# A two-block transformer kernel on one core: ScalarE copies a job's turned probabilities before, not after, the exponentials of the job three further on

## The chip, the cores and the metric

The kernel runs on one core of one Trainium2 chip. The metric is the device time of one execution in microseconds (us). The median of three runs of the kernel before is 2119.93 us; the three lie between 2114.59 and 2123.38 us.

## The reference, cut to what matters

Two transformer blocks are computed on 256 tokens of width 1024, all in float32. The first block has two layers; each has two SwiGLU feed-forward parts around a mixer. The mixer of its second layer is the three-branch attention (NSA) that the change touches; the rest of the program is not changed.

```
for each of 4 key groups g, 4 heads r in a group, branch in (compressed, selected, window):
    s = q @ k.T - slope[g, r] * distance          # masked where distance < 0
    p = exp(s - max) / sum(exp(s - max))
    o += sigmoid(gate[branch, g, r]) * (p @ v)
y = o @ w_out
```

With 256 tokens the selected branch holds all four 64-token blocks and the window of 512 holds all tokens, so both are causal attention over up to 256 keys; the compressed branch has 15 keys.

## The kernel before, in words

Weights come in 1 MB units on SyncE's queue. ScalarE (ACT) rounds each to a high part, VectorE (DVE) forms the low part, and TensorE (PE) makes three products per weight. Sub-layers follow one another in a Python list; each engine's program is written out by hand in the same order, and semaphores join them.

The attention is `nsa_pe`, `nsa_dve`, `nsa_act` and `nsa_pool`, one per engine, over 24 jobs (`nsa_jobs`): four groups of six. A job is one group, one tile of 128 queries (tt) and one branch (br), for four heads at once. The order in a group is (tt 0, br 1), (0, 2), (0, 0), (1, 0), (1, 1), (1, 2). Jobs of tile 0 in branches 1 and 2 have 128 keys, of tile 1 256, and jobs of branch 0 have 15. Each engine walks an index J:

- PE at J: the scores, where J opens a tile (J = 0 and 4 in each six); then it turns the probabilities of job J-3 (transposes, L2455), one 128-key block at a time, each into a slot, that is bank 4 or 5 in turn; slot n may be written when the content of slot n-2 has been copied out; then, at three J, a small product that turns a vector of the modulation (L2094), which takes a slot of its own; then, at fourteen J, a part of that vector's product with a 1 MB unit from memory (L2083); last the product of job J-4 with the values (L2480), which waits for the copies of that job.
- DVE at J: scores minus distances with the row minimum, four instructions (L1723; in branch 0 also L1729), which is what the exponentials of job J need; then the coefficients of job J-1 (L1743 to L1750), which wait for its exponentials; then the copy of the second 128-key block of job J-3, if it has one (L1757).
- GpSimd (POOL) scales the probabilities of a job by those coefficients (L848); PE's transposes of that job wait for it.
- ACT at J, before the change: the finished output of a tile, at two J in each six (L1138); the exponentials of job J (L1147, four instructions with row sums, or L1144, one, in branch 0); the copy of the first block of job J-3 out of its slot into `pT` (L1157); at J = 12 the first rounding of the attention's output (L908).

Every engine takes its instructions in the order of its program. The copy waits for two events of PE: that the transposes of the slot are done, and that the values' product of job J-5 has read the same half of `pT`. The core of the walk on ACT:

```
act.wait_ge(dve_s, t.at((tag, "bias", J)))        # then the exponentials of job J
...
i = J - 3
if i >= 2:
    act.wait_ge(pe_s, t.at((tag, "pv", i - 2)))
act.wait_ge(pe_s, t.at((tag, "slot", n)))
t.done(a.copy(pT[i % 2][0:w, 0, :], bank[4 + n % 2][0:w, :]), act_s, (tag, "evac", n))
```

On PE the same index decides who waits: `free_slot(n)` ahead of every transpose and of L2094 waits for the copy of slot n-2, and the values' product waits for `evac` of its job.

Of the kernel before, what the change touches and what calls it, by code (L numbers as in the profile page):

```python
# [12 lines left out]
P = 128  # L13
# [49 lines left out]
def trace(nc, t, io, out, stop):  # L63
    ctx = ExitStack()
    with ctx:
# [3 lines left out]
        def sem(name):  # L69
            return ctx.enter_context(nc.semaphore(name))  # L70
# [26 lines left out]
        bank = [bank_all[:, i, :] for i in range(8)]  # L97
# [29 lines left out]
        pe_s = sem("pe_s")  # L127
        dve_s = sem("dve_s")
        act_s = sem("act_s")
# [11 lines left out]
        for name in ("c", "c_2", "c_ctx_2", "ada_b", "kv_ada_b", "ada_b_2", "norm_g", "kv_norm_g", "norm1_g_2", "norm2_g_2",  # L141
                     "a_conv", "cmp_pos", "diff_subln_2"):
            n = int(np.prod(io[name].shape)) // P
# [180 lines left out]
        def unit_part(s, tag, n, q):  # L324

            return (w_used, s["u"] + n + 1) if q else (pe_s, t.at((tag, "pu", n)))
# [20 lines left out]
        nsa_slot = {x: n for n, x in enumerate(nsa_slots)}  # L347
# [239 lines left out]
        def n_stat(J, f):  # L587
            o = J % 8 * 32 + f * 4
            return w2[:, :, :].rearrange("p k d -> p (k d)")[:, o:o + R]

        def nsa_probs(J):

            g, tt, br, _ = nsa_jobs[J]
            if br == 0:
                return mid[:, 5120 + 64 * tt:5184 + 64 * tt].rearrange("p (r s) -> p r s", r=R)
            return probs[2 * tt + br - 1]
# [7 lines left out]
        def o_bank(K):  # L604
            return bank[6][:, 0:256]
# [4 lines left out]
        pT = [mid[:, o:o + 1024].rearrange("p (k n) -> p k n", k=2) for o in (10240, 4096)]  # L610
# [253 lines left out]
        def _(act):  # L864
            a = nc.scalar

            def split(n, i=None, per=0):

                if i is None and n >= n_units:
                    return  # L870
                s = n % RING
                k = 0 if i is None else i * per
                act.wait_ge(w_landed[s], 16 * (n // RING + 1) + (0 if i is None else i * (16 * per // RING)))
                if n >= RING or i is not None:

                    act.wait_ge(w_used, n - RING + 1 + k)
                a.copy(w_hi[:, s, :], stage[:, s, :]).then_inc(hi_done, 1)  # L877

            def mid_split(s, j, i=None, first=False):

                T = s["Td"]
                o = s["slots"]
                slot = j % RING
                c = 2 * j * T if i is None else i * (2 * RING * T) + 2 * j * T
                k = 0 if i is None else i * RING
                u = s["u"] + s["units"] + j
                if s["T"] == 512 and s["kind"] == "ffn" and j == 0 and i is None:
                    act.wait_ge(pe_s, t.at((f"s{s['n']}", "freed")))
                    act.wait_ge(mid_done, s["c"] + 2)
                elif s["T"] == 512 and s["kind"] == "ffn" and j == 1:  # L890
                    act.wait_ge(w_used, u - 1)
                    act.wait_ge(mid_done, s["c"] + 2 * s["bsteps"])
                elif s["T"] == 512 and j == 0 and i is None:
                    act.wait_ge(w_used, u)
                elif j >= RING or i is not None:
                    act.wait_ge(w_used, u - RING + 1 + k)
                if s["kind"] == "diff" and j == 0:
                    act.wait_ge(act_s, t.at((f"s{s['n']}", "evo", 1)))
                elif s["kind"] == "nsa":
                    act.wait_ge(act_s, t.at((f"s{s['n']}", "o", 2 * j + 1)))  # L900
                elif s["kind"] == "gqa" and j == 0:
                    act.wait_ge(act_s, t.at((f"s{s['n']}", "evO", 1)))
                elif s["kind"] not in ("ffn", "conv"):
                    act.wait_ge(act_s, t.at((f"s{s['n']}", "o")))
                elif i is None:

                    act.wait_ge(mid_done, s["c"] + (2 * j + 2 if j < RING else 2 * s["bsteps"]))
                a.copy(h_hi[:, o + slot * 2 * T:o + (slot + 1) * 2 * T], mid[:, bass.ds(c, 2 * T)]).then_inc(mhi_done, 1)  # L908
# [210 lines left out]
            def nsa_act(s, tag):  # L1119
                u = s["u"]  # L1120
                act.wait_ge(dve_s, t.at("q_scale"))
                for n in range(4):
                    split(u + n + AHEAD)
                    for q in range(2):
                        act.wait_ge(*unit_part(s, tag, n, q))
                        t.done(a.activation(qT[:, 2 * n + q, :], bank[2 * (n % 2) + q][:, 0:256], ACT.Copy,
                                            scale=q_scale[:, 2 * n + q:2 * n + q + 1]), act_s, (tag, "ev", n, q))
                split(u + 4 + AHEAD)
                act.wait_ge(w_used, u + 5)
                t.done(a.activation(gsig[:, :, :], bank[0][:, 0:96].rearrange("p (t c) -> p t c", t=2), ACT.Exp, scale=-1.0), act_s, (tag, "gexp"))  # L1130
                jobs = nsa_jobs
                for J in range(len(jobs) + 5):
                    if J - 5 in nsa_closes:
                        K = nsa_closes[J - 5]
                        g, tt = K // 2, K % 2
                        act.wait_ge(pe_s, t.at((tag, "pv", J - 5)))
                        o = mid[:, 0:2048].rearrange("p (c t) -> p c t", c=KC)[:, 2 * g:2 * g + 2, tt * P:(tt + 1) * P]
                        t.done(a.copy(o, o_bank(K).rearrange("p (c q) -> p c q", c=2)), act_s, (tag, "o", K))  # L1138
                    if J < len(jobs):
                        g, tt, br, nk = jobs[J]  # L1140
                        pr = nsa_probs(J)
                        act.wait_ge(dve_s, t.at((tag, "bias", J)))
                        if br == 0:
                            ins = a.activation(pr[:, :, 0:nk], pr[:, :, 0:nk], ACT.Exp, scale=-1.0)  # L1144
                        else:
                            for r in range(R):
                                ins = a.activation(pr[:, r, 0:nk], pr[:, r, 0:nk], ACT.Exp, scale=-1.0,  # L1147
                                                   bias=n_stat(J, 0)[:, r:r + 1], accum_out=n_stat(J, 1)[:, r:r + 1])
                        t.done(ins, act_s, (tag, "exp", J))
                    if 0 <= J - 3 < len(jobs):  # L1150
                        i = J - 3
                        w = min(P, jobs[i][3])
                        n = nsa_slot["t", i, 0]
                        if i >= 2:
                            act.wait_ge(pe_s, t.at((tag, "pv", i - 2)))
                        act.wait_ge(pe_s, t.at((tag, "slot", n)))
                        t.done(a.copy(pT[i % 2][0:w, 0, :], bank[4 + n % 2][0:w, :]), act_s, (tag, "evac", n))  # L1157
                    if J == 12:
                        mid_split(s, 0)

# [144 lines left out]
            for si, s in enumerate(subs):  # L1305
                tag = f"s{si}"
# [28 lines left out]
                elif s["kind"] == "conv":  # L1335
                    for j in range(4):
                        for q in range(3):
                            split(u + 3 * j + q + 2)
                    mid_split(s, 0)
                elif s["kind"] == "kv":  # L1340
                    kv_act(s, tag)
                    continue
                elif s["kind"] == "nsa":
                    nsa_act(s, tag)
                elif s["kind"] in ("diff", "gqa"):
                    wide_act(s, tag)
# [1425 lines left out]
```

## Time and profile before

| what | value |
|---|---|
| median of 3 runs | 2119.93 us |
| profiled execution, its own time | 2112.27 us |
| its span, first to last instruction | 2110.5 us |
| mean granted TensorE clock | 0.988 |
| busy share PE, DVE, ACT, POOL | 96%, 65%, 45%, 4% |
| attention jobs, first scores to last values' product | about 831 to 920 us of the span |

A profiled execution gives the durations; the runs' median is what a prediction is held against. Line numbers (L1157) are those of the kernel. Times in rows count from the start of the span. A row of the timeline has the start, the busy time, the engine, the line, the operation with its shapes, and in brackets the idle time just before it with what ended it. PE's rows overlap, because matmuls are pipelined: the next group often begins a little before the last one's busy time is over. Each transpose or product in float32 can show more than one instruction.

### The profile page before, as it was taken

What the parts mean: (1) busy time and instruction counts of PE and PEld (TensorE: products, weight loads), DVE (VectorE), ACT (ScalarE), POOL (GpSimd) and SP (SyncE); (2) the same over time, 40 slices, a digit from 0 to 9 for tenths busy, and PEclk for the clock granted to TensorE, in tenths of its full rate; (3) what the DMA queues carried; (4) which work ended last, traced back from release to release, by engine and by line L of the source; (5) the groups of instructions that cost most, each with busy time, mean ns of one, the idle gap of its engine ahead of it and who ended that gap; (6) DMA issues with size and microseconds to landing.
All of it is one profiled execution on the core that took longest, in us unless ns stands there. A gap on an engine that the chain in (4) does not pass through costs nothing.

```text
span 2110.5 us, 33633 instructions
## 1 busy us (share of the span) xinstructions
PE 2035.4 (96%) x13545; PEld 1800.8 (85%) x13545; DVE 1377.2 (65%) x1934; ACT 941.2 (45%) x1420; POOL 93.8 (4%) x126
## 2 busy tenths in 40 slices
PE   5999999999899999899999999999999999999999
PEld 3998898998799987459988998688888888978997
DVE  3768798777776786557766764957546334856444
ACT  4344535344543445554355445943222323664343
POOL 2000000000100000310001000010000001100000
PEclk8999999999999999999999999999999999999999
DMA  9797877888768885547855321024444222416553
GB/s 343 262 317 280 299 262 263 302 279 310 240 240 279 299 289 188 183 162 261 294 174 181 98 84 61 1 101 140 148 151 159 99 99 72 140 53 209 182 179 116
DMA packets 246617, 411.38 MB, mean 195 GB/s; under 512 B 10236, under 2 KB 191957, under 8 KB 246485
## 3 DMA queue, kind: packets, MB, share of 16 engines
q1 hardware_dynamic: 245888, 409.31, 56.7%
q8 instruction: 93, 1.52, 0.3%
q14 instruction: 39, 0.32, 0.0%
q10 hardware_dynamic: 597, 0.23, 0.0%
HBM read 408.47 MB, written 1.05 MB: 194 GB/s over the span
## 4 chain that ended last, share of the span: by engine, by line
PE 80%; DVE 10%; ACT 5%; DMA 2%; issue 2%; SPq 0%; POOL 0%; DVEq 0%; ACTq 0%
PE bank L2254 20%; PE bank L2151 14%; PE bank L2153 14%; PE bank L2152 14%; PE bank L2331 2%; PE bank L2333 2%; PE bank L2332 2%; DVE w_lo L1382 2%; DVE gate_b L1438 1%; DMA stage<-in_ffn_w_in 1%; PE bank L2107 1%; ACT w_hi L877 1%; PE bank L2502 1%; PE bank L2206 1%; DVE mid L1544 1%
## 5 line engine op out<-in xcount | busy, mean ns | idle before, releaser
L1382 DVE TENSOR_TENSOR w_lo<-stage,w_hi 128x2048 fp32r<-128x2048 f32 x255 | 582.8, 2292 | 428.0 <-ACT w_hi L877 427.8
L877 ACT CAST w_hi<-stage 128x2048 fp32r<-128x2048 f32 x255 | 485.7, 1906 | 633.5 <-PE bank L2254 208.2
L2151 PE MATMUL bank<-h_hi,w_hi 128*128 128x256 f32 (+1 forms) x2336 | 698.2, 299 | 1.1 <-ACT mid L1098 1.1
L2153 PE MATMUL bank<-h_hi,w_lo 128*128 128x256 f32 (+1 forms) x2336 | 695.2, 298 | 0.0
L2152 PE MATMUL bank<-h_lo,w_hi 128*128 128x256 f32 (+1 forms) x2336 | 695.2, 298 | 0.0
L2151 PEld LDWEIGHTS bank<-h_hi,w_hi 128*128 128x128 f32 x2336 | 447.3, 191 | 14.8 <-issue 2.1
L2153 PEld LDWEIGHTS bank<-h_hi,w_lo 128*128 128x128 f32 x2336 | 447.2, 191 | 12.6
L2152 PEld LDWEIGHTS bank<-h_lo,w_hi 128*128 128x128 f32 x2336 | 447.4, 192 | 12.3
L2254 PE MATMUL bank<-w_hi,h_hi 128*128 128x512 f32 x776 | 243.6, 391 | 1.9 <-DVE mid L2019 1.3
L2254 PE MATMUL bank<-w_lo,h_hi 128*128 128x512 f32 x776 | 242.4, 389 | 0.0
L2254 PE MATMUL bank<-w_hi,h_lo 128*128 128x512 f32 x776 | 242.3, 389 | 0.0
L1438 DVE SCALAR_TENSOR_TENSOR gate_b<-ada,cond,gate_b 128x1024 f32<-128x1024 f32 x182 | 231.7, 1283 | 5.8 <-DVE gate_b L1438 0.5
L2254 PEld LDWEIGHTS bank<-w_hi,h_lo 128*128 128x128 f32 x776 | 145.7, 188 | 30.5
L2254 PEld LDWEIGHTS bank<-w_lo,h_hi 128*128 128x128 f32 x776 | 145.7, 188 | 30.4
L2254 PEld LDWEIGHTS bank<-w_hi,h_hi 128*128 128x128 f32 x776 | 144.2, 188 | 31.9 <-DVE mid L2019 1.7
L2331 PE MATMUL bank<-w_hi,h_hi 128*128 128x256 f32 (+1 forms) x552 | 158.9, 288 | 5.2 <-DVE mid L1667 4.7
L2332 PE MATMUL bank<-w_lo,h_hi 128*128 128x256 f32 (+1 forms) x552 | 156.9, 284 | 0.0
L2333 PE MATMUL bank<-w_hi,h_lo 128*128 128x256 f32 (+1 forms) x552 | 156.8, 284 | 0.0
L1325 ACT ACTIVATE silu_t<-bank 128x256 f32<-128x256 f32 (+1 forms) x132 | 53.7, 418 | 208.0 <-PE bank L2153 193.5
L1950 DVE TENSOR_TENSOR mid<-silu_t,bank 128x256 f32 (+3 forms) x132 | 60.3, 463 | 95.2 <-PE bank L2153 94.0
L2331 PEld LDWEIGHTS bank<-w_hi,h_hi 128*128 128x128 f32 x552 | 106.8, 193 | 6.6 <-issue 5.8
L2332 PEld LDWEIGHTS bank<-w_lo,h_hi 128*128 128x128 f32 x552 | 106.8, 194 | 0.2 <-issue 0.2
(266 smaller groups left out, 1961.1 us busy)
## 6 DMA issues: line engine op xcount, KB each, us to landing
ada<-in_ada_w SPq DMA_DIRECT2D x114, 1024.0 KB, 5.8
stage<-in_ffn_w_in SPq DMA_DIRECT2D x88, 1024.0 KB, 9.3
stage<-in_ffn_w_out SPq DMA_DIRECT2D x44, 1024.0 KB, 5.1
stage<-in_ffn_w_gu SPq DMA_DIRECT2D x44, 1024.0 KB, 5.1
stage<-in_ffn_w_down SPq DMA_DIRECT2D x22, 1024.0 KB, 5.0
stage<-in_a_w_in SPq DMA_DIRECT2D x12, 1024.0 KB, 7.3
stage<-in_diff_w_in SPq DMA_DIRECT2D x12, 1024.0 KB, 5.2
ada<-in_kv_ada_w SPq DMA_DIRECT2D x8, 1024.0 KB, 5.8
```

The costliest lines, as they stand in the source:

```text
L877: a.copy(w_hi[:, s, :], stage[:, s, :]).then_inc(hi_done, 1)
L1325: a.activation(silu_t[:, q, 0:T], bank[up_bank(s, j, i) + q][:, 0:T], ACT.Silu).then_inc(silu_done, 1)
L1382: v.tensor_tensor(w_lo[:, s, :], stage[:, s, :], w_hi[:, s, :].bitcast(F32), ALU.subtract).then_inc(lo_done, 1)
L1438: ins = v.scalar_tensor_tensor(out=acc[c], in0=w, scalar=cond[:, b, kk, c:c + 1], in1=acc[c], op0=ALU.mult, op1=ALU.add)
L1950: v.tensor_tensor(mid[:, bass.ds(o, T)], silu_t[:, q, 0:T], bank[up_bank(s, j, i) + 2 + q][:, 0:T], ALU.mult).then_inc(mid_done, 1)
L2151: m.matmul(dst[:, 0:T], wh, h_hi[:, h0:h0 + T], start=(k == ks[0]), stop=False)
L2152: m.matmul(dst[:, 0:T], wh, h_lo[:, h0:h0 + T], start=False, stop=False)
L2153: ins = m.matmul(dst[:, 0:T], wl, h_hi[:, h0:h0 + T], start=False, stop=(k == ks[-1]))
L2254: ins = m.matmul(y_bank(T, tt, h)[:, :], a_[:, r:r + P], w_[:, slot, kc * D + h * 512:kc * D + (h + 1) * 512], start=first and n == 0, sto ...
L2331: m.matmul(dst, h_hi[:, r], w_hi[:, slot, c], start=(k == ks[0]), stop=False)
L2332: m.matmul(dst, h_hi[:, r], w_lo[:, slot, c], start=False, stop=False)
L2333: ins = m.matmul(dst, h_lo[:, r], w_hi[:, slot, c], start=False, stop=(k == ks[-1]))
```

## The change

In `nsa_act` the block that copies the first 128 keys of job J-3 out of its slot is moved ahead of the exponentials of job J. Its waits move with it. Nothing is added or taken away; no other engine's program is changed.

```diff
                         t.done(a.copy(o, o_bank(K).rearrange("p (c q) -> p c q", c=2)), act_s, (tag, "o", K))
+                    if 0 <= J - 3 < len(jobs):
+                        i = J - 3
+                        w = min(P, jobs[i][3])
+                        n = nsa_slot["t", i, 0]
+                        if i >= 2:
+                            act.wait_ge(pe_s, t.at((tag, "pv", i - 2)))
+                        act.wait_ge(pe_s, t.at((tag, "slot", n)))
+                        t.done(a.copy(pT[i % 2][0:w, 0, :], bank[4 + n % 2][0:w, :]), act_s, (tag, "evac", n))
                     if J < len(jobs):
                         g, tt, br, nk = jobs[J]
...
                         t.done(ins, act_s, (tag, "exp", J))
-                    if 0 <= J - 3 < len(jobs):
-                        i = J - 3
-                        w = min(P, jobs[i][3])
-                        n = nsa_slot["t", i, 0]
-                        if i >= 2:
-                            act.wait_ge(pe_s, t.at((tag, "pv", i - 2)))
-                        act.wait_ge(pe_s, t.at((tag, "slot", n)))
-                        t.done(a.copy(pT[i % 2][0:w, 0, :], bank[4 + n % 2][0:w, :]), act_s, (tag, "evac", n))
                     if J == 12:
                         mid_split(s, 0)
```

## Rows read from the trace of the kernel before

**Rows 1.** Who waited on PE, 831 to 920 us: total us, times, longest.

```profile
PE bank L2094 <- ACT mid L1157: 4.1, 3, 2.1
PE bank L2480 <- ACT mid L1157: 3.4, 4, 1.2
...
PE bank L2083 <- DMA ada<-in_ada_w: 0.2, 1, 0.2
```

**Rows 2.** Who waited on PE, 920 to 1110 us, the longest.

```profile
PE bank L2206 <- DVE mid L1528: 3.8, 3, 2.1
```

**Rows 3.** Timeline of PE: values' products, transposes and L2094, with waits.

```profile
842.24 0.66 PE L2455 MATMUL bank<-ident,gate_b 128*128 128x128 f32 x4
...
846.03 0.65 PE L2480 MATMUL bank<-mid 128*64 128x256 f32 x4 [0.71 <-ACT mid L1157]
...
849.21 0.61 PE L2455 MATMUL bank<-ident,mid 128*15 128x128 f32 x4
...
851.33 1.16 PE L2455 MATMUL bank<-ident,diag 128*128 128x128 f32 x8
854.11 1.05 PE L2094 MATMUL bank<-sel,ada_row 128*128 128x4 f32 x8 [1.63 <-ACT mid L1157]
...
868.31 0.65 PE L2480 MATMUL bank<-mid 128*64 128x256 f32 x4 [0.74 <-ACT mid L1157]
...
876.90 1.87 PE L2094 MATMUL bank<-sel,ada_row 128*128 128x4 f32 x8 [2.15 <-ACT mid L1157]
...
897.59 1.12 PE L2455 MATMUL bank<-ident,diag 128*128 128x128 f32 x4 [0.83 <-ACT mid L1157]
...
915.01 0.65 PE L2480 MATMUL bank<-mid 15*64 15x256 f32 x4 [1.24 <-ACT mid L1157]
```

**Rows 4.** Timeline of ACT, 843 to 859 us: first exponentials of a job, copies.

```profile
843.43 0.51 ACT L1147 ACTIVATE diag<-diag,w 128x256 f32<-128x256 f32 x1 [1.39 <-DVE w L1723]
...
849.66 0.40 ACT L1147 ACTIVATE gate_b<-gate_b,w 128x128 f32<-128x128 f32 x1 [1.24 <-DVE w L1723]
...
851.22 0.56 ACT L1157 COPY mid<-bank 15x512 f32<-15x512 f32 x1
851.68 0.36 ACT L1138 COPY mid<-bank 128x256 f32<-128x256 f32 x1
851.95 0.40 ACT L1147 ACTIVATE gate_b<-gate_b,w 128x128 f32<-128x128 f32 x1
...
853.50 0.56 ACT L1157 COPY mid<-bank 128x512 f32<-128x512 f32 x1
853.96 0.25 ACT L1144 ACTIVATE mid<-mid 128x60 f32<-128x60 f32 x1
858.13 0.59 ACT L1157 COPY mid<-bank 128x512 f32<-128x512 f32 x1 [3.92 <-PE bank L2455]
```

**Rows 5.** Timeline of the last jobs, 907 to 920 us, of PE, ACT and POOL.

```profile
909.06 0.66 PE L2455 MATMUL bank<-ident,gate_b 128*128 128x128 f32 x4
...
917.19 1.09 PE L2455 MATMUL bank<-ident,silu_t 128*128 128x128 f32 x8
...
909.97 0.51 ACT L1147 ACTIVATE diag<-diag,w 128x256 f32<-128x256 f32 x1 [2.34 <-DVE w L1723]
...
911.96 0.57 ACT L1157 COPY mid<-bank 128x512 f32<-128x512 f32 x1
...
915.20 1.89 POOL L848 TENSOR_TENSOR silu_t<-silu_t,w 128x1024 f32<-128x1024 f32 x1 [0.55 <-DVE w L1750]
```

**Rows 6.** Stretches: length, busy PE, PEld, DVE, ACT, POOL, granted clock, DMA share, GB/s.

```profile
856.00:860.00 4.00, 4.00 (x24) 2.45 (x20) 1.00 (x9) 0.59 (x1) 1.04 (x1) 0.57 0.65 202
...
876.50:883.50 7.00, 6.60 (x28) 3.84 (x28) 2.32 (x15) 1.09 (x3) 1.04 (x1) 0.52 0.16 65
...
897.50:900.50 3.00, 2.91 (x13) 0.93 (x14) 1.99 (x13) 2.56 (x12) 1.39 (x2) 0.50 0.06 25
```

**Rows 7.** Timeline of DVE: the row sum that waits for job 8's exponentials.

```profile
860.24 0.21 DVE L1743 TENSOR_REDUCE w<-mid 128x4 f32<-128x60 f32 x1
```

## The prediction

> **What bounds the kernel now.** I read three views in turn: who waits on PE, the timelines of PE, ACT, DVE and POOL through the attention jobs, and the granted clock by stretch. PE is busy almost throughout, so what counts is where it stands still. Between 831 and 920 us nearly all that waiting is for one ACT instruction, the copy L1157: 4.1 us of the small products L2094, 3.4 us of the values' products, and once 0.83 us of transposes, 8.3 us in all; the one DMA wait is 0.2 us [rows 1, 3]. So ACT's order is the limit there, although ACT has room. Behind the jobs the longest waits of the next sub-layer are for DVE, 3.8 us in three, and none for a DMA is among those I read [rows 2]; a gain made in the jobs should reach the end.
>
> **The change part by part.** The same 24 copies, at the same length, stand one place earlier: a copy no longer waits for the exponentials of its own J, and those now wait for the copy. No DMA, and nothing on SP's or POOL's queue, is moved. Two things are to be priced at each place: the exponentials that no longer lie ahead of a copy, and the copy that now lies ahead of them.
>
> *First wait (job 1's copy).* The transposes end at 842.24 + 0.66 = 842.90, but the copy stands behind job 4's exponentials, which begin at 843.43, and PE waits 0.71 us until 846.03 [rows 3, 4]. After the change ACT copies at 842.90; it takes 0.46 (853.50 to 853.96), and job 4's exponentials begin on time. PE gains 0.71 us.
>
> *Second wait (first L2094).* PE arrives 0.71 us sooner. Job 3's transposes then end at 849.21 + 0.61 - 0.71 = 849.11; its copy takes ACT to about 849.6, where job 6's exponentials begin, as before (849.66) [rows 3, 4]. These take 1.56 (to 851.22), the output copy 0.27 (851.68 to 851.95), and then comes job 4's copy, with 0.61 from its start to PE's (853.50 to 854.11): 849.6 + 1.56 + 0.27 + 0.61 = 852.04 instead of 854.11. In short, the chain loses job 7's exponentials (1.56) and the earlier copy (0.46): 2.0 us, the 0.71 included. PE would have been ready at 854.11 - 1.63 - 0.71 = 851.77, so 0.3 us of waiting remains.
>
> *Third and fourth waits.* The pattern repeats six jobs later. The 0.74 at 868.31 goes. The 2.15 at 876.90 is the same chain with the same two pieces taken out, plus the rounding at J = 12 which stays: 2.0 us for both, and 0.74 + 2.15 - 2.0 = 0.9 remains [rows 3].
>
> *Fifth wait.* In the third group the transposes at 897.59 waited 0.83. They wait for job 15's copy, which now comes before job 18's exponentials; but the last L2094 waits for job 17's copy, and both sets of exponentials (jobs 18 and 19) still lie ahead of that one, the first now behind a copy of 0.46. I keep 0.83 - 0.46 = 0.4 us; the bounds are 0 and 0.83.
>
> *The tail.* Behind the last scores the end is set by a chain over ACT, DVE and POOL, not by PE: job 23's scaling ends at 915.20 + 1.89 = 917.09 and its transposes begin at 917.19 [rows 5]. So the 1.24 at 915.01 [rows 3], and the 0.7 that is left of L2480's 3.4 [rows 1], are worth nothing: behind the copy, the scaling is late next. That chain gets longer: job 19's transposes end at 909.06 + 0.66 = 909.72, the copy then takes 0.46, and job 22's exponentials begin at about 910.2 instead of 909.97. Loss 0.2 us. Job 23's already stood behind a copy, job 19's (911.96), and now stand behind job 20's: no change.
>
> *Exponentials elsewhere.* In the branch with 15 keys they are held much longer. Job 8's, at 853.96, will wait for job 5's copy at 858.13, about 4 us later [rows 4]. DVE sums them only at 860.24, because it is behind its own work [rows 7]: the shift of all by 2 us changes both alike, and some 860.24 - 858.13 - 0.46 - 0.25 = 1.4 us of cover is left. I cost this at nothing; if the cover is gone, the delay passes over DVE and POOL to PE three jobs later.
>
> *Sum at the clock of before:* 2.0 + 2.0 + 0.4 - 0.2 = 4.2 us. Bounds: all 8.3 us of waiting gone; or the rival that ends slower, below.
>
> *The clock.* In three stretches TensorE was granted mostly 1.2 GHz instead of 2.4: 856 to 860 (0.57), 876.5 to 883.5 (0.52) and 897.5 to 900.5 (0.50) [rows 6]. Each lies just behind a wait for a copy: 1.63, 2.15 and 0.83 us. Busy time times the missing clock gives 4.00 x 0.43 = 1.7, 6.60 x 0.48 = 3.2 and 2.91 x 0.50 = 1.5, together 6.3 us at most. After the change the waits ahead of them are 0.3, 0.9 and about 0.4. The waits of 0.71 and 0.74 were not followed by a fall, the 0.83 was; so I take the first and third stretch as regained, 3.2 us, and the second as kept. It is the least certain term: the wait of 1.24 at 915.01 was not followed by a fall either, so waiting alone does not decide. Ends: 0 and 6.3 us; a new fall elsewhere would make it negative by some 1.5, the smallest of the three.
> The Trainium skill, page "TensorE: Matmul & The Clock Gate", section "HAM oscillation — how this bites in real kernels", says that an engine that halts between bursts of matmuls is throttled, and begins the next burst at the low clock. By that rule, with the waits cut, all three stretches would come back, 4.2 + 6.3 = 10.5 us; the trace agrees at three waits and not at the 1.24.
>
> Together 4.2 + 3.2 = 7.4 us. The profiled execution took 2112.27 us, so it would take 2104.9. The median of the runs, 2119.93, is 7.7 us above it and outside the profile; taken from the median the forecast is **2112.5 us**. The runs differ by 4 to 5 us from their median, and 0.5% (10.6 us) is about what a measurement of this kernel can tell from no change.
>
> **The rivals.**
> *All the clock comes back.* 10.5 us, 2109.4. For it: each stretch starts behind a wait on this copy. Against: the second keeps 0.9 us of wait.
> *The waits go and the clock does not follow.* 4.2 us, 2115.7; with one more fall of 1.5, 2117.2. For it: the 1.24 without a fall shows that rows of one run don't settle when it falls.
> *The gain stays in the jobs.* A later sub-layer waits for weights instead, or the scaling (POOL) binds in each tile as it does in the tail; 2119.9. Against: the DMA wait of 0.2 and no DMA in the waits behind [rows 1, 2]; POOL's scaling is close only at the end [rows 5].
> *Slower: the copy holds the exponentials.* ScalarE stands at a copy whose transposes are late while its exponentials are ready. Place: jobs 8, 14 and 20. Price: job 8's exponentials are held 858.13 + 0.46 - 853.96 = 4.6 us [rows 4]; with the like hold in two more groups at the most 13.9, less the 4.2: 9.7 us, 2129.6. It decides only from the point where the hold outlasts DVE's own arrival, 860.24 [rows 7], and there 1.4 us is left; so only what exceeds that cover counts, if PE comes late by more than it. Where that excess is half of the price, 13.9 / 2 - 4.2 = 2.8 us are lost, 2122.7.
> The Trainium skill, page "TensorE: Matmul & The Clock Gate", its table of figures, calls ScalarE's queue a strict FIFO, so nothing behind a waiting copy can pass. By that rule the hold is certain, not its price; the trace agrees: the copy at 858.13 stood 3.92 us and nothing of ACT ran meanwhile.
> That the change does not do what it says is no rival: ACT's instructions run in the order of its program in every row read.
>
> **How the numbers follow.** Chances: the forecast 0.45, its own range 2109.5 to 2116; all clock back 0.15; no clock back 0.22; gain lost 0.10; slower 0.08. The range for 8 in 10 takes the first three cases, most of the lost gain, and the half-width of the runs: from 2109.4 less some 3 to 2119.9 plus 1, that is 2106 to 2121. Faster by over 0.5% is below 2109.3: half of the second case and a fifth of the first, 0.16. Slower by over 0.5% is above 2130.5, past the full price of the slower rival, 0.02 with what I have not seen. Within 0.5%: 0.82.
>
> **What would show it.** In the profile after: PE's waits for L1157 fall from 8.3 to about 2 us; L2094 waits 0.3, 0.9 and about 0.5; the values' products no longer wait for L1157; in the last job PE's transposes wait for POOL. ACT's exponentials wait behind copies that wait for PE. The first scores to the last values' product take 4 to 7 us less, with one low stretch instead of three. I am wrong if L2094 waits as long as before, if DVE's coefficients (L1743 to L1750) wait for ACT by several us, or if the low-clock stretches are as many and as long as before.

## The result, and the profile after

The first measurement beside the kernel before gave 2105.3 us, the median of three runs (2101.74 to 2105.9), against 2119.93; the ratio is 0.9932 [0.9908, 0.9957], so 0.7% faster. That is 14.6 us where 7.4 were forecast, and lies below the range of 2106 to 2121. The profiled executions are closer together: 2112.27 us before (an execution that is not one of the three), 2105.3 us after, spans of 2110.5 and 2103.6 us, 6.9 us apart. Which of the two differences is the change's is the main question of the experiments.

Who waited on PE in the jobs, kernel after, to be set beside [rows 1] (total us, times, longest; the copy's line is now L1146, the exponentials' L1155 and L1152):

```profile
PE bank L2094 <- ACT mid L1146: 2.1, 3, 0.9
PE bank L2455 <- POOL diag L848: 1.5, 1, 1.5
PE bank L2439 <- ACT gsig L1130: 0.4, 1, 0.4
PE bank L2455 <- POOL gate_b L848: 0.2, 1, 0.2
```

The 8.3 us of waiting for the copy have become 2.1, all at L2094. The values' products (L2480) don't wait for the copy any more, and a wait for POOL has come in, once. The timeline of PE has the places that answer to [rows 3], with the jobs' first L2083 ahead of them and the last scores (L2439) in their place:

```profile
835.30 3.64 PE L2083 MATMUL bank<-ada,cond 128*32 128x512 f32 x16
...
844.54 0.65 PE L2480 MATMUL bank<-mid 128*64 128x256 f32 x4
...
851.33 1.05 PE L2094 MATMUL bank<-sel,ada_row 128*128 128x4 f32 x8 [0.40 <-ACT mid L1146]
...
863.14 0.65 PE L2480 MATMUL bank<-mid 128*64 128x256 f32 x4
...
870.46 1.05 PE L2094 MATMUL bank<-sel,ada_row 128*128 128x4 f32 x8 [0.93 <-ACT mid L1146]
...
886.58 1.09 PE L2455 MATMUL bank<-ident,diag 128*128 128x128 f32 x8
...
891.09 1.06 PE L2094 MATMUL bank<-sel,ada_row 128*128 128x4 f32 x8 [0.73 <-ACT mid L1146]
...
895.69 1.99 PE L2439 MATMUL bank<-mid 64*128 64x512 f32 x8
...
903.56 1.29 PE L2455 MATMUL bank<-ident,diag 128*128 128x128 f32 x8 [1.48 <-POOL diag L848]
...
905.99 1.97 PE L2455 MATMUL bank<-ident,silu_t 128*128 128x128 f32 x8
...
911.36 0.73 PE L2254 MATMUL bank<-w_hi,h_hi 128*128 128x512 f32 x2
```

In the kernel before the first L2083, the last scores and the first product of the output projection (L2254) stand at:

```profile
835.70 3.64 PE L2083 MATMUL bank<-ada,cond 128*32 128x512 f32 x16
...
907.14 1.99 PE L2439 MATMUL bank<-mid 64*128 64x512 f32 x8
...
920.24 0.73 PE L2254 MATMUL bank<-w_hi,h_hi 128*128 128x512 f32 x2
```

Three L2094 wait 0.40, 0.93 and 0.73 us where 1.63, 2.15 and 0.29 (4.1 in all) stood. The second L2094 runs in 1.05 us; before it needed 1.87, at the low clock. From the first L2083 to the first L2254 it takes 76.1 us (835.30 to 911.36) where it took 84.5 (835.70 to 920.24): 8.5 us less for the attention. On ACT, beside [rows 4], the copy of job 4 now stands ahead of the exponentials of job 7, and those of job 8 behind a copy that waits:

```profile
848.42 0.57 ACT L1146 COPY mid<-bank 15x512 f32<-15x512 f32 x1 [0.87 <-PE bank L2455]
848.90 0.40 ACT L1155 ACTIVATE gate_b<-gate_b,w 128x128 f32<-128x128 f32 x1
...
850.46 0.34 ACT L1138 COPY mid<-bank 128x256 f32<-128x256 f32 x1
850.71 0.57 ACT L1146 COPY mid<-bank 128x512 f32<-128x512 f32 x1
851.18 0.40 ACT L1155 ACTIVATE gate_b<-gate_b,w 128x128 f32<-128x128 f32 x1
...
854.64 0.58 ACT L1146 COPY mid<-bank 128x512 f32<-128x512 f32 x1 [1.81 <-PE bank L2455]
855.12 0.26 ACT L1152 ACTIVATE mid<-mid 128x60 f32<-128x60 f32 x1
```

The granted clock, in the stretches of [rows 6] and in one at the end of the jobs (length, busy PE, PEld, DVE, ACT, POOL, clock, DMA share, GB/s):

```profile
856.00:860.00 4.00, 4.00 (x28) 1.68 (x28) 1.21 (x10) 1.11 (x3) 0.28 (x1) 1.00 0.77 254
876.50:883.50 7.00, 7.00 (x49) 2.70 (x45) 4.10 (x23) 4.59 (x17) 1.22 (x2) 1.00 0.59 205
897.50:900.50 3.00, 3.00 (x24) 1.27 (x24) 2.90 (x17) 2.14 (x8) 0.28 (x1) 1.00 0.00 0
904.50:911.50 7.00, 6.90 (x31) 3.73 (x30) 1.38 (x2) 1.00 (x3) 1.44 (x1) 0.53 0.01 2
```

All three low stretches are gone, and a new one follows the wait for POOL. (Another stretch, of 10 us at 0.50, opens the jobs at about 829 us in both traces, and all the other traces of this study have one like it; the change doesn't touch it.) Further on the clock falls where it did not fall before, and this is where 8.5 us of gain become 6.9 at the end of the span:

```profile
1360.00:1370.00 10.00, 10.00 (x46) 9.02 (x45) 4.32 (x4) 7.96 (x10) 0.00 (x0) 0.74 0.01 2
1900.00:1910.00 10.00, 7.18 (x46) 5.13 (x45) 7.53 (x21) 8.28 (x18) 2.62 (x2) 0.83 0.59 213
```

In the trace before, the stretches of 10 us from 1350 to 1380 and from 1900 to 1920 all have a granted clock of 1.00. Nothing of the change is there, and the second profile of the kernel before, shown below, has a fall between 1370 and 1380 too.

### The profile page after: what moved, and what is told of

Its sections match the earlier page's. It is cut to its first block, busy times and chain, and to the rows that moved or that the text cites. A ratio compares the mean times of both kernels' runs of the same rounds, so it can differ in the third digit from the quotient of the medians.

```text
span 2103.6 us, 33633 instructions
## 1 busy us (share of the span) xinstructions
PE 2034.4 (97%) x13545; PEld 1801.8 (86%) x13545; DVE 1375.6 (65%) x1934; ACT 941.0 (45%) x1420; POOL 93.8 (4%) x126
## 3 DMA queue, kind: packets, MB, share of 16 engines
HBM read 408.47 MB, written 1.05 MB: 195 GB/s over the span
## 4 chain that ended last, share of the span: by engine, by line
PE 81%; DVE 9%; ACT 5%; DMA 2%; issue 2%; SPq 0%; POOL 0%; DVEq 0%; ACTq 0%
PE bank L2254 20%; PE bank L2151 14%; PE bank L2153 14%; PE bank L2152 14%; PE bank L2331 2%; PE bank L2333 2%; PE bank L2332 2%; DVE w_lo L1382 2%; DVE gate_b L1438 1%; DMA stage<-in_ffn_w_in 1%; PE bank L2107 1%; ACT w_hi L877 1%; PE bank L2502 1%; PE bank L2206 1%; DVE mid L1544 1%
## 5 line engine op out<-in xcount | busy, mean ns | idle before, releaser
L2151 PEld LDWEIGHTS bank<-h_hi,w_hi 128*128 128x128 f32 x2336 | 447.3, 191 | 14.6 <-issue 2.1
L2254 PE MATMUL bank<-w_hi,h_hi 128*128 128x512 f32 x776 | 244.0, 392 | 1.9 <-DVE mid L2019 1.3
L2254 PE MATMUL bank<-w_lo,h_hi 128*128 128x512 f32 x776 | 242.4, 389 | 0.0
L2254 PE MATMUL bank<-w_hi,h_lo 128*128 128x512 f32 x776 | 242.2, 389 | 0.0
L2254 PEld LDWEIGHTS bank<-w_lo,h_hi 128*128 128x128 f32 x776 | 145.8, 188 | 30.5
L2254 PEld LDWEIGHTS bank<-w_hi,h_hi 128*128 128x128 f32 x776 | 144.4, 188 | 32.1 <-DVE mid L2019 1.7
L2254 PEld LDWEIGHTS bank<-w_hi,h_lo 128*128 128x128 f32 x776 | 145.7, 188 | 30.5
```

Source lines behind the costliest of these rows:

```text
L2151: m.matmul(dst[:, 0:T], wh, h_hi[:, h0:h0 + T], start=(k == ks[0]), stop=False)
L2254: ins = m.matmul(y_bank(T, tt, h)[:, :], a_[:, r:r + P], w_[:, slot, kc * D + h * 512:kc * D + (h + 1) * 512], start=first and n == 0, sto ...
```

## The experiments

Theory A was that the gain is made of two terms, waits on ACT's copy and the clock that falls behind such waits, 7 to 9 us together, and that the first 14.6 us came from three runs on each side. Theory B was that the profiled execution before was untypically good, and the gain really is near 15. All kernels were timed beside the kernel before, which so came to 77 runs; the changed kernel came to 20. The last column is worked out: one straight line of time over mean granted clock, with one slope for all kernels and a level for each, read at a clock of 0.985. The slope is 1.46 us for 0.001 of clock. The three first runs of before have no clock on record and are not in the table; those of the changed kernel are.

| kernel | runs | mean us | lowest to highest | mean clock | us at clock 0.985 |
|---|---|---|---|---|---|
| before | 77 | 2117.8 | 2111.2 to 2125.0 | 0.9841 | 2116.5 |
| changed | 20 | 2108.6 | 2101.7 to 2115.1 | 0.9872 | 2111.9 |
| chain_only | 6 | 2109.9 | 2108.0 to 2111.3 | 0.9880 | 2114.3 |
| rest_only | 12 | 2116.5 | 2113.6 to 2120.8 | 0.9846 | 2115.9 |
| tail_old | 12 | 2108.9 | 2097.8 to 2114.2 | 0.9873 | 2112.1 |
| before_filled | 10 | 2111.9 | 2106.9 to 2118.2 | 0.9871 | 2115.0 |
| after_filled | 10 | 2106.7 | 2103.0 to 2114.6 | 0.9872 | 2110.0 |
| round_late | 6 | 2107.4 | 2104.7 to 2109.6 | 0.9873 | 2110.8 |
| all_three | 6 | 2101.7 | 2098.1 to 2106.0 | 0.9902 | 2109.3 |

A single run lies about 1.4 us off its line, so a level is known to about 0.3 us (before) to 1.1 us (six runs), at 95%. The slope isn't the same for every kernel: the runs of before alone give 1.26, those of the changed kernel 1.75.

**The same two kernels again.** No edit.

> The changed kernel once more, in five rounds beside the kernel before. Theory A: the true gain is what the two profiles show inside the attention, some 8 to 9 us less what the clock takes elsewhere, so 7 to 9 us faster, and the 14.6 us between the two medians of three runs was made large by the spread of the runs of before. Theory B: the profiled execution of before was a lucky one and its usual execution has more low-clock stretches than the profile shows; then the gain stays at 13 to 16 us. Both: PE's waits for the copy near 2 us, last values' product some 8 us earlier after the first scores.

> The kernel before against itself: ratio 1.000 within 0.002. Theory A: its new profile shows a span near 2110 us and the same three low-clock stretches at the waits of 1.6, 2.2 and 0.8 us. Theory B: a span of 2115 us or more with more or longer low-clock stretches than the first profile had.

> The changed kernel again on the chip of the one above, to set them side by side. Over its 12 runs so far it took 2108.9 us in the mean, at a mean granted clock of 0.9873, against 2117.6 at 0.9842 of the kernel before: 7 to 9 us faster is expected again, and a run at 0.991 near 2102, one at 0.984 near 2114.

Measured: the changed kernel 2111.53 us, median of nine, ratio 0.9966 [0.9951, 0.9980]; and 2108.43, median of eight on another occasion, ratio 0.9952 [0.9937, 0.9966]. The kernel before against itself 1.0004 [0.9994, 1.0015]. Over all runs the means are 9.1 us apart (2117.8 and 2108.6), 0.43%; by the spread of the runs this is 7.3 to 10.9 us at 95%. So A has the size; but B is right that the first profile was a good execution: 2112.27 us at a mean clock of 0.988, where the 77 runs have 0.9841, and only 3 of the 77 took as little. The second profile of before took 2116.39 us (its span 2114.7) at 0.984. Three stretches of it in the jobs, and three outside:

```profile
859.50:863.50 4.00, 4.00 (x24) 2.40 (x20) 1.41 (x11) 0.70 (x2) 0.92 (x1) 0.59 0.70 219
880.00:887.00 7.00, 6.67 (x30) 3.86 (x32) 2.65 (x17) 1.09 (x4) 1.04 (x1) 0.55 0.15 59
900.50:904.00 3.50, 2.93 (x14) 0.93 (x14) 2.40 (x13) 3.05 (x13) 1.88 (x2) 0.59 0.11 46
...
320.00:330.00 10.00, 10.00 (x38) 8.06 (x37) 9.33 (x8) 2.62 (x3) 0.00 (x0) 0.83 0.91 307
590.00:605.00 15.00, 12.85 (x100) 10.56 (x99) 7.94 (x19) 4.35 (x5) 0.00 (x0) 0.89 0.30 87
1370.00:1380.00 10.00, 7.46 (x39) 6.90 (x40) 5.03 (x9) 8.48 (x14) 0.00 (x0) 0.83 0.01 2
```

In the jobs these are the three falls of [rows 6] again, behind the same three waits, which are the same to 0.1 us (4.1, 3.4 and 0.8 in all); they stand 3 to 4 us later because the jobs begin 3.4 us later. The three stretches outside have a granted clock of 1.00 in the first profile. So what the usual execution of before loses to the clock beyond the first profile lies, in this one, outside the jobs. The five profiles of the two kernels, by PE's rows (us; "jobs" is first L2083 to first L2254, "end" is last scores to first L2254):

| profile | time | clock | first L2083 | last scores | first L2254 | jobs | end |
|---|---|---|---|---|---|---|---|
| before, first | 2112.27 | 0.988 | 835.70 | 907.14 | 920.24 | 84.5 | 13.1 |
| before, second | 2116.39 | 0.984 | 839.08 | 910.79 | 923.89 | 84.8 | 13.1 |
| changed, first | 2105.30 | 0.988 | 835.30 | 895.69 | 911.36 | 76.1 | 15.7 |
| changed, second | 2107.76 | 0.987 | 838.03 | 898.64 | 914.38 | 76.4 | 15.7 |
| changed, third | 2109.96 | 0.987 | 836.23 | 900.38 | 916.11 | 79.9 | 15.7 |

In the jobs the change gains 7.3 us in the mean of these profiles (84.7 to 77.4). The third of the changed kernel gains less because two falls are back, behind L2094's waits of 0.92 and 0.73 us:

```profile
875.00:880.00 5.00, 5.00 (x30) 2.09 (x24) 2.28 (x15) 0.89 (x4) 0.52 (x2) 0.66 0.53 163
895.00:900.00 5.00, 5.00 (x29) 2.22 (x30) 1.32 (x15) 0.74 (x2) 0.75 (x2) 0.66 0.87 311
```

Whether the other 1.8 of the 9.1 us lie in the jobs of executions that were not profiled, or outside, is not shown. The runs of the changed kernel follow the clock as well: among the nine the shortest, 2102.13 us, has 0.991 and the longest, 2115.06, 0.984; among the eight, where this was expected, 2104.21 us has 0.990 and 2112.45 has 0.984. What separates runs of one kernel is mostly the clock.

**Which of the copies counts.** In chain_only the copy goes ahead at four J only; rest_only has the other twenty.

Against the changed kernel the block ahead of the exponentials gets a condition, and the block that was moved stands again behind them for the other J (rest_only has the two conditions the other way round):

```diff
-                    if 0 <= J - 3 < len(jobs):
+                    if 0 <= J - 3 < len(jobs) and J in (7, 13, 18, 20):
...
                         t.done(ins, act_s, (tag, "exp", J))
+                    if 0 <= J - 3 < len(jobs) and not (J in (7, 13, 18, 20)):
...
```

> The copy goes ahead of the exponentials only at J = 7, 13, 18 and 20, the copies that the small products L2094 and the transposes at 897.59 waited for. Theory A: L2094's waits lose one set of exponentials (1.56 us) each at the first two; the waits of the values' products, 0.7 each, stay; 3.5 us less in the jobs at equal clock, and if the clock follows the waits some 3 to 5 us more, 6 to 8 us in all. Rival: every copy counts alike, then 4 of 24 moves bring little, 1 to 2 us.

> The other 20 copies go ahead, those at J = 7, 13, 18 and 20 stay behind. Theory A: the waits of the values' products (0.71, 0.74, 0.74, 1.24) go, but L2094 takes most of it back, since its copy still stands behind a set of exponentials; L2094 gains only the earlier copy, 0.46 us each time: about 1 us in all, the long waits of L2094 grow to 2.0 to 2.6 us and the low-clock stretches behind them stay. Rival: the 20 moves bring their share, 3 us or more.

Measured: chain_only 2110.52 us, ratio 0.9966 [0.9953, 0.9978]; rest_only 2115.86, ratio 0.9996 [0.9986, 1.0006]. Who waited on PE, chain_only (the copy that stays behind is L1165; L2102 is the small product, L2488 the values' product, L2463 the transposes):

```profile
PE bank L2488 <- ACT mid L1165: 3.4, 4, 1.3
PE bank L2102 <- ACT mid L1146: 1.4, 3, 0.6
PE bank L2463 <- ACT mid L1165: 1.4, 1, 1.4
```

and rest_only:

```profile
PE bank L2102 <- ACT mid L1165: 4.4, 2, 2.5
PE bank L2463 <- POOL diag L848: 1.5, 1, 1.5
PE bank L2463 <- ACT mid L1165: 0.8, 1, 0.8
```

Twenty of the 24 moves bring about 1 us, which the ratio can't tell from nothing: the values' products stop waiting and the small products wait longer by nearly as much, 4.4 us in two. The four moves that take a set of exponentials out of the way of L2094 bring 7 to 8 us. At equal clock they bring 2.2 us (2116.5 - 2114.3), less than the 3.5 expected. The 1.3 us between are about what a new wait takes, that of job 17's transposes for a copy that stays behind; in the timeline of PE, chain_only:

```profile
892.58 1.06 PE L2463 MATMUL bank<-ident,silu_t 128*128 128x128 f32 x8 [1.37 <-ACT mid L1165]
```

The rest of their gain is, by the line, the clock (0.9880 against 0.9841).

**The end of the jobs.** From J = 22 the old order stands.

```diff
-                    if 0 <= J - 3 < len(jobs):
+                    if 0 <= J - 3 < len(jobs) and J < 22:
...
                         t.done(ins, act_s, (tag, "exp", J))
+                    if 0 <= J - 3 < len(jobs) and not (J < 22):
...
```

> The change everywhere but at J = 22 and later, where the copy stands behind the exponentials as before. The theory of the tail: behind the last scores the chain over ACT, DVE and POOL sets the end; so PE's two waits for the copy (0.7 and 1.2) come back and nothing is lost by it, and from the last scores to the last values' product it is 0.2 us shorter at equal clock; against the kernel before some 7 to 9 us faster, as the full change. Rival: the copies of the last jobs are worth their waits, 2 us; then this one is 2 us slower than the full change.

Measured: 2111.3 us, ratio 0.9960 [0.9942, 0.9977]; at equal clock 2112.1 beside 2111.9 of the full change. Its waits on PE:

```profile
PE bank L2102 <- ACT mid L1146: 2.1, 3, 0.9
PE bank L2488 <- ACT mid L1165: 2.0, 2, 1.2
```

The 2.0 us of waiting at the last values' products are back, and cost nothing that these runs can tell; the 0.2 us that the old order should gain is too small for the spread. Where the clock holds, the waits have nothing behind them: chain_only has this order at the end too, at a granted clock of 1.00 from 901 to 915, and from the last scores to the transposes of job 23 it took 10.05 us (901.73 to 911.78), as before. In the profile of tail_old the clock fell behind the wait of 1.2 us, and the same piece took 11.32 us (901.47 to 912.79):

```profile
909.50:917.00 7.50, 7.50 (x36) 4.75 (x36) 1.38 (x2) 1.81 (x4) 1.90 (x1) 0.54 0.01 2
```

**The clock alone.** PE gets something to do while it waits; ACT's order stays that of before.

```diff
                         n = nsa_slot["v", nsa_vec[J - 1][0], 0]
+                        pe.wait_ge(ada_rowed, rowed(rv(s["v"] + nsa_vec[J - 1][0])))
+                        for _ in range({7: 10, 13: 14, 20: 0}[J]):
+                            m.transpose(bank[7][:, 0:P], ident[:, :], ident[:, :])
                         free_slot(n)
```

> The kernel before, with 10 and 14 transposes of the unit matrix into an idle bank ahead of the first and the second L2094, where PE otherwise stands still for 1.6 and 2.2 us: the waits stay as long to the clock of the wall, but PE works in them. Theory of the clock: the low-clock stretches behind those two waits go, mean granted clock up by 0.001 to 0.002, 2 to 4 us faster than before, with ACT's order as before. Rival: the falls come by chance or from something else, then no gain, or up to 0.5 us lost where the transposes outlast a wait.

Measured: 2111.41 us, ratio 0.9975 [0.9959, 0.9991], mean clock 0.9871 against 0.9841. The timeline of PE and the stretch behind, before_filled (L2461 is the filling):

```profile
852.79 1.25 PE L2461 MATMUL bank<-ident 128*128 128x128 f32 x10
854.58 1.06 PE L2094 MATMUL bank<-sel,ada_row 128*128 128x4 f32 x8 [0.53 <-ACT mid L1157]
...
873.49 1.69 PE L2461 MATMUL bank<-ident 128*128 128x128 f32 x14
875.80 1.06 PE L2094 MATMUL bank<-sel,ada_row 128*128 128x4 f32 x8 [0.62 <-ACT mid L1157]
```

```profile
857.00:862.00 5.00, 5.00 (x40) 2.64 (x40) 1.92 (x14) 1.52 (x4) 0.81 (x2) 1.00 0.68 219
878.00:884.00 6.00, 6.00 (x42) 2.54 (x40) 3.25 (x19) 1.80 (x4) 1.02 (x2) 1.00 0.55 175
905.00:922.00 17.00, 15.01 (x71) 8.84 (x68) 4.98 (x20) 9.32 (x27) 4.08 (x3) 0.70 0.00 1
```

L2094 still waits for ACT's copy at both places, yet the kernel is 5.9 us faster in the mean, for 24 transposes whose result nobody reads. At equal clock its level is 1.5 us below that of before (2115.0 and 2116.5), so most of it, by the line, is clock; the 1.5 are not explained. [rows 6] give the two stretches that are gone a price of 1.7 + 3.2 = 4.9 us. This is the experiment that shows that the standing still, by way of the clock, has a price of its own: ACT's order is as before, the two stretches are at full clock, and the runs are shorter. The profile alone wouldn't show it, since this execution took 2114.02 us, more than the kernel's mean. The third row also shows that the clock can fall elsewhere instead: this execution has a long low stretch at the end of the jobs, behind the two waits of 0.7 and 1.3 us that both profiles of before passed at full clock.

**The new low stretch.** The same filling in the changed kernel, where PE waits for POOL.

```diff
+                        if J >= 25:
+                            pe.wait_ge(dve_s, t.at(("half", s["pv"])))
+                            for _ in range({25: 9, 26: 4}[J]):
+                                m.transpose(bank[7][:, 0:P], ident[:, :], ident[:, :])
                         pe.wait_ge(pool_s, t.at((tag, "scaled", i)))
```

> The changed kernel, with 9 and 4 transposes of the unit matrix ahead of the turning of the last two jobs, where PE waits for POOL (1.5 and 0.5 us). Theory of the clock: the new low-clock stretch at the end of the jobs goes, 2 to 3 us faster than the changed kernel where that had it. Rival: it stays, because what falls there is set by something else; then the time is the changed kernel's within 1 us.

Measured: 2105.32 us, ratio to before 0.9952 [0.9939, 0.9965]; in the mean 1.9 us below the changed kernel. In its profile the end of the jobs runs at full clock (L2459 are the transposes, L2484 the values' products):

```profile
902.34 1.09 PE L2459 MATMUL bank<-ident,diag 128*128 128x128 f32 x8 [0.17 <-POOL diag L848]
...
904.78 1.09 PE L2459 MATMUL bank<-ident,silu_t 128*128 128x128 f32 x8 [0.18 <-POOL silu_t L848]
905.80 2.10 PE L2484 MATMUL bank<-mid 128*64 128x256 f32 x16
```

where the changed kernel's transposes of the last job took 1.97 us at the low clock. The mean clock of its runs is not higher, 0.9872: its two longest, 2111.28 and 2114.6 us, have 0.985 and 0.983. So the stretch is gone in the profile, and the 2 us are not beyond the spread of the runs. The profiles say more than the runs here: from the last scores to the first L2254 it took 13.4 us in both profiles with this filling (after_filled and all_three), and 15.6 to 15.7 in all five that have the wait of 1.5 us for POOL unfilled (three of the changed kernel, rest_only, round_late). Behind this wait the clock fell every time.

**A shorter chain, and all together.** round_late puts the rounding from J = 12 to J = 14 on ACT and from 14 to 16 on DVE; all_three has this, the filling at the end, and 2, 3 and 4 transposes ahead of the three L2094.

```diff
-                    if J == 12:
+                    if J == 14:
                         mid_split(s, 0)
...
+                        for _ in range({7: 2, 13: 3, 20: 4}[J]):
+                            m.transpose(bank[7][:, 0:P], ident[:, :], ident[:, :])
                         free_slot(n)
```

> The changed kernel with the first rounding of the attention's output two J later on ACT and DVE (J = 14 and 16): it stood on the chain to the second L2094, 0.5 us of that wait of 0.9. Theory of the chain: the second L2094 waits 0.4 instead of 0.9 and the jobs are 0.5 us shorter. Rival: something else is as late there, then no change; a loss if DVE's later rounding holds its queue.

> The changed kernel with the later rounding, the transposes ahead of the last two jobs, and 2, 3 and 4 transposes of the unit matrix ahead of the three L2094, which wait 0.4, 0.4 and 0.7 us. If the terms add: about 1 us for the rounding and 2 us for the clock, 3 us faster than the changed kernel, 11 to 13 us faster than before, mean granted clock 0.988 or more in nearly all its runs. Rival: what is left of the spread in the clock comes from other parts of the program; then this is the changed kernel with filled last jobs, within 1 us.

Measured: round_late 2108.17 us, ratio 0.9955 [0.9941, 0.9970]; L2094's waits are 1.5 us in place of 2.1, so the 0.5 us was there, and the time is 1.2 us below the changed kernel in the mean, inside the spread. all_three 2100.98 us, ratio 0.9927 [0.9910, 0.9943], its six runs at clocks of 0.988 to 0.992: 6.9 us below the changed kernel in the mean, more than the 3 expected, and the best version of this study. From 840 to 915 us its granted clock is 1.00 throughout.

## Why the prediction was wrong, point by point

*What bounds the kernel* held: PE's waits for one copy in ACT's order. 8.3 us went to 2.1, and the loss of a set of exponentials ahead of L2094 carries the change (chain_only against rest_only).

*The five waits.* Forecast for the three L2094: 0.3, 0.9 and about 0.5 left; measured 0.40, 0.93 and 0.73. The 0.71, the 0.74 and the 0.83 went as forecast. The reading that L2094 takes back what a values' product gains was right too: rest_only.

*The tail.* POOL's scaling became what PE waits for, 1.48 us, as forecast, though at job 22's transposes and not the last job's. From the last scores to the transposes of job 23 it took 10.05 us before (907.14 to 917.19) and 10.30 after (895.69 to 905.99): 0.2 us longer, the size forecast. The term left out the fall of the clock behind that wait: from the last scores to the first L2254 it is 13.1 us in both profiles of before and 15.7 in all three of the changed kernel, a loss of 2.6 us where 0.2 was put.

*The held exponentials.* Job 8's ended at 855.12 + 0.26 = 855.38 and DVE's row sum began at 856.32, 0.9 us of cover where 1.4 was forecast. No wait on PE came of it, so the slower rival did not decide.

*The sum at equal clock.* Forecast 4.2 us; the levels in the table are 4.6 us apart (2116.5 and 2111.9), or 3.7 to 5.2 with the two kernels' own slopes.

*The clock* is the term of the sum that failed. I took 3.2 us: the first and third stretch regained, the second kept. In two profiles of the changed kernel all three are gone, in the third two short ones are there, and in all three a new one of 7 us follows the wait for POOL. The sum counted no new fall, and the bound named for one was 1.5 us. In size, the mean clock rises by 0.0031 between the 77 runs of before and the 20 of the changed kernel, which at 1.46 us for 0.001 is 4.5 us, known to about 1.5. With the 4.6 us of the levels this makes the 9.1 between the means, but by the way the line is drawn, so it is no check of the split. Against 9.1 us, known to about 1.8, the 7.4 are a fifth too small, which is hardly beyond the noise.

*The median as a base.* The median of the three runs stood 7.7 us above the profile, and I called this gap "outside the profile". By the line 5.7 us of it are clock ((0.988 - 0.9841) x 1460), and about 2 come from a median of three that stands above the mean of the 77. In the second profile of before that clock is lost outside the jobs, where the change has no hold; so nothing on record says that the change could win it back.

*The range* failed by its allowance for the runs, "less some 3". The result lies 7.2 us below the forecast: 2.2 because 2119.93 stands above the mean of the 77 runs, 1.7 because the gain of the means is 9.1 and not 7.4, and 3.3 because 2105.3, a median of three runs with clocks of 0.988, 0.991 and 0.989, stands below the mean of the 20 (clock 0.9872). The two medians erred in opposite directions, by 5.5 us together; these and the 9.1 are the 14.6. That they did so is chance, not mechanism.

*The rule on bursts.* The Trainium skill, page "TensorE: Matmul & The Clock Gate", section "HAM oscillation — how this bites in real kernels", would, as I read it, have all the stretches come back with the waits. The Trainium skill's example in that section has waits for DMA of 3 to 5 us; those in the jobs here are at most 2.2. The runs agree with its direction (before_filled: 5.9 us for work put into two waits). How far all three come back they don't settle: with waits of 0.4 to 0.93 us left at L2094, they did in two profiles of the changed kernel and not in the third.

What stays open: behind which of the short waits the clock falls in a given execution. Behind the waits of 1.63, 2.15 and 0.83 it fell in both profiles of before, and behind the wait of 1.5 for POOL in all five that have it. Behind L2094's 0.92 and 0.73 it fell in one profile of the changed kernel out of three, and behind the last two values' products (0.74 and 1.24) in neither of before but in before_filled and tail_old. That the slope of time over clock is cause and not only company was shown by the filling for two waits; for the falls elsewhere in the program it is argued.

## What to carry to other kernels

Where engines run in program order, a short copy that frees a bank for PE belongs ahead of long work that nobody waits for soon; look for the few places where PE really waits on it, since four moves of 24 carried this change. Before costing a clock term from one trace, set the trace's mean granted clock beside those of the other runs: a profiled time 8 us below the median said that the usual execution loses more than the trace shows. Then ask of a second profile where it loses it: here outside the part that was changed. And a wait of PE that can't be removed can be worth filling.

## What the runs showed of the hardware

Transposes of a constant matrix, put into waits of 1.6 and 2.2 us, made the kernel before 5.9 us faster in the mean (2117.8 to 2111.9) with the order of ACT unchanged. Waits of 0.7 to 2.2 us were followed by falls to 1.2 GHz that lasted 3 to 10 us. Two executions of the kernel before had the same three falls behind the same three waits (1.63, 2.15 and 0.83 us), while waits of 0.7 to 1.3 us were followed by a fall in some executions and not in others. A wait of 1.5 us for POOL near the end of the jobs was followed by one in all five profiles that have it, and 13 transposes put into the last waits for POOL took it away in both that have these.
